# A hybrid two-layer decoder step on eight cores: four changes of order and one split, in attention, first trunk and sliding layer

## What was changed

Five things are done. In groups 1 and 3 of the latent attention the first page step moves from behind the group's first maxima to ahead of them. The last pair of heads is divided one head at a time. The first output product of trunk 0 makes all products of the high weights by the high source first, then those of the low weights, and waits for the weights' high part where it waited for their low part. In trunk 0's loop the row's high part on ScalarE stands before the cast of slab f+3, and the row's low part on GpSimd before that slab's low part. In the sliding layer, VectorE takes `maximum(1)` behind `normalise(0)`, and `normalise(1)` ahead of `few_maximum`.

```diff
-    def product_high(self, out, n, k, x_hi, start):
+    def product_high(self, out, n, k, x_hi, high, start):
         hi, lo = (part[:, n % self.RING, k * P:(k + 1) * P] for part in (self.hi, self.lo))
-        self.nc.tensor.matmul(out, lo, x_hi, start=start, stop=False)
-        return self.nc.tensor.matmul(out, hi, x_hi, start=False, stop=False)
+        return self.nc.tensor.matmul(out, hi if high else lo, x_hi, start=start, stop=False)
...
                         if g:
                             keys(g)
+                        if g % 2:
+                            sample_x[g][0]()
                         for hh in range(HG):
                             maxima(g, hh)
-                            if sample_x[g][hh] is not None:
+                            if sample_x[g][hh] is not None and (hh or g % 2 == 0):
                                 sample_x[g][hh]()
...
+                    def normalised_even(j):
+                        dve.wait_ge(pv_out, 2 * j + 1)
+                        a = pvs[:, 2 * j % 3, :]
+                        ch.link(V.tensor_copy(rd[0:DV, :], a[DV:P, :]))
+                        ch.link(V.reciprocal(rd[0:DV, :], rd[0:DV, :]))
+                        V.tensor_tensor(mix[0:DV, 4 + j, 0:LT], a[0:DV, :], rd[0:DV, :], ALU.mult)
+
+                    def normalised_odd(j):
+                        dve.wait_ge(pv_out, 2 * j + 2)
+                        b = pvs[:, (2 * j + 1) % 3, :]
+                        ch.link(V.reciprocal(rd[DV:P, :], b[0:DV, :]))
+                        V.tensor_tensor(mix[DV:P, 4 + j, 0:LT], b[DV:P, :], rd[DV:P, :], ALU.mult)
...
                     normalised(6)
                     sample_turned()
-                    normalised(7)
+                    normalised_even(7)
+                    normalised_odd(7)
                     sample_end()
...
                             for f in range(KF):
-                                parts.low(pool, "G", s_gu[layer] + f + RING)
                                 pool.wait_ge(a_hi_done, f + 1)
                                 nc.gpsimd.tensor_tensor(a_lo[:, f, :], rows[:, f % 3, :], a_hi[:, f, :].bitcast(F32), ALU.subtract).then_inc(a_done, 1)
+                                parts.low(pool, "G", s_gu[layer] + f + RING)
...
-                            if split and m == 0:
-                                pe.wait_ge(parts.lo_done["D"], 1)
-                            elif m % per_out == 0:
+                            if m % per_out == 0 and not (split and m == 0):
                                 (parts if split else stream).open(pe, i)
                             if split and m == 0:
+                                pe.wait_ge(parts.hi_done, 1)
                                 for g, (k0, k1) in enumerate(SRC):
                                     pe.wait_ge(src_hi_done, g + 1)
                                     for k in range(k0, k1):
                                         if k == kout // 2:
-                                            pe.wait_ge(parts.lo_done["D"], 2)
-                                        parts.product_high(out[:, 0:n], i, k, src_hi[:, k, :], k == 0)
+                                            pe.wait_ge(parts.hi_done, 2)
+                                        parts.product_high(out[:, 0:n], i, k, src_hi[:, k, :], True, k == 0)
+                                for k in range(kout):
+                                    if k % (kout // 2) == 0:
+                                        pe.wait_ge(parts.lo_done["D"], k * 2 // kout + 1)
+                                    parts.product_high(out[:, 0:n], i, k, src_hi[:, k, :], False, False)
...
                             if split:
+                                row_high(f)
                                 parts.high(act, s_gu[layer] + f + RING)
-                                row_high(f)
...
                     rotated(10)
-                    maximum(1)
                     rotated(11)
                     few_queries()
                     normalise(0)
+                    maximum(1)
                     maximum(2)
+                    normalise(1)
                     few_maximum()
-                    normalise(1)
                     turned(0)
```

## The computation

```python
def mla_sample_attn(...):      # one new token against 8192 cached positions, in pages of 128
    s_past = einsum(q_lat, past_ckv) + einsum(q_rope, past_kr)
    p = softmax(concat([s_past, s_new]));  o_lat = einsum(p, past_ckv) + ...
def mla_prompt_attn(...):      # causal softmax(q k) v, 16 heads
def swa_prompt_attn(...):      # window 128, softmax with a sink per head
def conv_ffn(h, buf, w_gate, w_up, conv_w, conv_b, w_down):
    g = h @ w_gate;  u = h @ w_up
    c = conv_b + sum(conv_w[j] * gp[:, j:j + t] for j in range(3))
    return (gelu(c) * u) @ w_down
# layer: x = x + mix @ w_out;  x = x + conv_ffn(rmsnorm(x))
```

## Baseline

| | before |
|---|---|
| time, median of 3 runs | 990.54 us (989.52 to 994.57) |
| profiled execution, its own time | 998.02 us |
| its span (slowest core, core 3) | 996.2 us |
| TensorE matmul busy | 947.6 us, 95% |
| VectorE busy | 561.5 us, 56% |
| ScalarE busy | 352.1 us, 35% |
| GpSimd busy | 237.5 us, 24% |
| spans of cores 0 to 7 | 981.3, 973.7, 991.8, 996.2, 980.9, 982.0, 979.9, 979.0 us |
| granted TensorE clock of cores 0 to 7 | 0.941, 0.949, 0.895, 0.892, 0.945, 0.944, 0.947, 0.949 |

### Its profile

One profiled execution on the slowest core, in us unless ns is written; L12 is line 12 of the kernel. 1 busy time (PEld: TensorE's weight loads), 2 busy tenths in 40 slices (PEclk: granted clock), 3 DMA queues, 4 the chain that ended last, 5 costly groups with the idle time before them and its releaser, 6 DMA issues. The chain is left out here.

```text
span 996.2 us, 15092 instructions; the slowest of 8 cores (973.7 to 996.2 us)
## 1 busy us (share of the span) xinstructions
PE 947.6 (95%) x6123; PEld 802.0 (80%) x6123; DVE 561.5 (56%) x1052; ACT 352.1 (35%) x704; POOL 237.5 (24%) x173
## 2 busy tenths in 40 slices
PE   6999999999999999999899999999999979999996
PEld 2666877776576576576699999999998849999996
DVE  1397958488758877760365788885233461433301
ACT  1343523443313323325355555555330232322200
POOL 0104730145332001110035455554440000000000
PEclk9998888799999999999978888888889877888888
DMA  9921118122122103221166344444553613667674
GB/s 211 273 68 41 58 47 243 44 64 65 43 64 64 43 4 123 87 86 61 37 186 230 138 165 167 166 143 146 160 183 123 180 43 136 246 229 243 234 241 135
DMA packets 38733, 129.99 MB, mean 130 GB/s; under 512 B 7488, under 2 KB 18532, under 8 KB 31272
## 3 DMA queue, kind: packets, MB, share of 16 engines
q1 hardware_dynamic: 32776, 111.20, 35.1%
q0 software_dynamic: 5888, 17.83, 5.8%
HBM read 127.35 MB, written 1.09 MB: 129 GB/s over the span
## 5 line engine op out<-in xcount | busy, mean ns | idle before, releaser
L193 POOL TENSOR_TENSOR sb_trunk_weights_lo<-sb_stream_raw,sb_trunk_weights_hi 128x384 fp32r<-128x384 f32 (+1 forms) x45 | 102.9, 2287 | 180.1 <-ACT sb_trunk_weights_hi L172 180.0
L1021 PE MATMUL ps_bank<-sb_queries,sb_s_powers 97*128 97x260 f32 (+5 forms) x512 | 137.6, 385 | 7.4 <-ACT sb_s_powers L1166 3.8
L1021 PEld LDWEIGHTS ps_bank<-sb_queries,sb_s_powers 97*128 97x128 f32 (+1 forms) x512 | 88.7, 190 | 38.1 <-issue 15.4
L193 DVE TENSOR_TENSOR sb_trunk_weights_lo<-sb_stream_raw,sb_trunk_weights_hi 128x1536 fp32r<-128x1536 f32 (+2 forms) x45 | 72.9, 1622 | 63.0 <-ACT sb_trunk_weights_hi L172 62.9
L210 PE MATMUL ps_bank<-sb_trunk_h_hi,sb_trunk_weights_lo 128*128 128x262 f32 x352 | 107.5, 305 | 0.0
L211 PE MATMUL ps_bank<-sb_trunk_h_hi,sb_trunk_weights_hi 128*128 128x262 f32 x352 | 107.0, 304 | 0.0
L212 PE MATMUL ps_bank<-sb_trunk_h_lo,sb_trunk_weights_hi 128*128 128x262 f32 x352 | 107.0, 304 | 0.0
L380 POOL DMA_INDIRECT sb_stream_raw<-cache_T,sb_page_rows x64 | 69.6, 1087 | 132.0 <-PE ps_bank L947 63.1
L1657 PE MATMUL ps_bank<-sb_trunk_h,sb_stream_raw 128*128 128x132 f32 x704 | 95.7, 309 | 0.0
L1657 PEld LDWEIGHTS ps_bank<-sb_trunk_h,sb_stream_raw 128*128 128x128 f32 x704 | 95.5, 223 | 0.0
L172 ACT CAST sb_trunk_weights_hi<-sb_stream_raw 128x2048 fp32r<-128x2048 f32 (+2 forms) x45 | 73.6, 1637 | 29.1 <-PE ps_bank L212 27.9
(11 more groups left out here) (411 smaller groups left out, 1809.9 us busy)
## 6 DMA issues: line engine op xcount, KB each, us to landing
sb_stream_raw<-f_w_gu SPq DMA_DIRECT2D x44, 1024.0 KB, 5.7
sb_stream_raw<-f_w_down SPq DMA_DIRECT2D x32, 704.0 KB, 4.2
sb_stream_raw<-e_w_out SPq DMA_DIRECT2D x8, 768.0 KB, 7.4
sb_stream_raw<-o_w_in SPq DMA_DIRECT2D x6, 1024.0 KB, 5.7
sb_stream_raw<-o_w_out SPq DMA_DIRECT2D x4, 1024.0 KB, 6.1
sb_e_w_in<-e_w_in SPq DMA_DIRECT2D x2, 1536.0 KB, 15.4
sb_e_w_in<-e_w_in SPq DMA_DIRECT2D x8, 256.0 KB, 8.9
sb_x_chunk<-x SPq DMA_DIRECT2D x2, 1024.0 KB, 14.7
```

What stands on the lines that cost most here:

```text
L193: where.tensor_tensor(self.lo[:, n % self.RING, cols], self.stream.raw[:, n % SLOTS, cols], self.hi[:, n % self.RING, cols].bitcast(F32), ...
L1021: mm = MM(out[:, c0:LT], kaug[0:rows, hh, kb * P:(kb + 1) * P], qaug[0:rows, h, c0:LT], start=True, stop=kb < 5)
```

## A guess before measuring

With the slowest core's TensorE busy 95% of the span, changes pay only where it waits. Terms +6 - 1.1 - 1.0 + 0 + 1.2 = +5 us gave 994.5 us, allowing for some clock won back; 8 in 10 between 987.5 and 1000.5.

## Measured

Run time went up by 0.79%.

The changed kernel took 998.99 us (median of 10 runs) against 991.97 us for the kernel before in the same measurement: the ratio is 1.0079, with a 95% interval of 1.006 to 1.0098. It became about 7 us slower. The two profiled executions themselves took 998.02 us before, more than any of the ten timed ones (987.04 to 995.54 us), and 997.7 us after; one pair of executions doesn't show the difference, the stages do.

What follows compares the result with a forecast made beforehand.

Steps and rivals of the forecast that it cites:

- The slab's cast comes 1.04 us later in each turn: First trunk's gate and up loop: ScalarE's slab copy stands behind the row product and the row's cast, 1.04 us later.
- Moving GpSimd's low part of the row gives 0.45 us back: Same loop: GpSimd's a_lo (0.92 us) leaves the stretch where VectorE's second conv tap runs; estimated 0.45 us back.
- The turn grows by 0.6 us: Same loop: 0.6 us over 19 turns, some 11 us; TensorE's slab lead and an earlier last a_lo take half: +6.
- way to "not slower": First trunk's loop: extra time stays inside TensorE's lead on the lowest-clock core, small gains remain, ending at 989 us.
- Page steps ahead of the first maxima of two groups: -1.1: Latent attention: the page step ahead of two maxima fills part of three 3.8 us waits on key copies: -1.1 us.
- The last two heads divided apart: -1.0: Way into the trunk: two short copies and one product of 0.42 us are taken out: -1.0 us.
- Products of the high weights first in the first output product: 0: First output product: its 4.6 us wait ends earlier, but high products run at ScalarE's source-splitting pace: 0 net.
- New order of VectorE's maxima in the sliding layer: +1.2: Sliding layer: the maximum at 796.00 moves behind other work; its exponentials and ScalarE's later work come later: +1.2 us.
- clock that might be won back: Where TensorE waits, some clock may be won back; given as the reason for taking 994.5 us.

## Looking back

### Why the prediction was right in direction and main cause, and where its sizes were off

**The main cause.** The kernel became 0.79% slower (998.99 against 991.97 us, ratio 1.006 to 1.0098) because in the first trunk's gate and up loop ScalarE now casts the finished row before it casts the weight slab that is three ahead. The row waits for the gelu and for VectorE's product, so the slab's cast starts 1.31 us behind the gelu's start and not 0.33. VectorE goes through its work in order: it makes the slab's low part before the next conv taps, and the next gelu needs the taps. So the delay goes once round the chain gelu, row, casts, low part, taps, gelu (the ring), and the turn grew from 6.32 us (6.35 and 6.36 on cores 2 and 3) to 6.97 us on every core. The changed kernel with only these two ScalarE lines in the old order had turns of 6.32 us again and took 0.9973 times (0.9949 to 0.9997) as long as the kernel before; the kernel before with the loop's two new orders alone took 1.0112 times as long (1.0066 to 1.0157).

**Step by step.**
- *The slab's cast comes 1.04 us later in each turn.* Right: with ScalarE's order alone the turn was 7.30 us, 0.98 more than 6.32.
- *Moving GpSimd's low part of the row gives 0.45 us back.* Mechanism half right, size off: it gave 0.33 (7.30 against 6.97). It comes from the second tap, which took 0.85 us beside this operation and 0.49 without. In the changed loop GpSimd does it in 0.65 us while ScalarE casts the slab and no low part of the weights runs. GpSimd's new order without ScalarE's gave nothing in the turn (6.32 us), as the operation then stood beside VectorE's low part and took 2.02 us.
- *The turn grows by 0.6 us, which is some 11 us over the loop; about half is taken up by split slabs in stock and by an earlier last low part, so +6.* The turn was right (0.65). The half was not: what is hidden depends on the core's clock. From one slab's first product to the next one's, TensorE took 5.84 us at a granted clock of 1.00 and 6.45 us at 0.82. On the six cores at 1.00 it was thus faster than the ring's 6.32 us. Its stock of split slabs was used up after some ten slabs in the kernel before and after some five in the changed one, and from then on TensorE waited for the ring in each turn (core 0 before had 11 such waits, up to 0.3 us). So nothing was left to hide a longer turn: their loop rose from 134 to at least 147 us, +13, and behind it only some 0.9 us came back: the wait of 4.2 us for the last low part went, but waits of 1.2 and 2.1 us for the next slabs' low parts came. On cores 2 and 3, at 0.82, TensorE had been slower than the ring and never waited in the loop; there 141.9 us became 147.0, +5.1. So the +6 lay near the two slow cores' cost by luck: what was hidden there was hidden by their clock, and no last low part had held them up. The forecast's way to "not slower", that TensorE's lead on the core with the lowest clock hides all of the ring's extra time, did not come true: 6.97 us a turn is more than the 6.45 us of these cores.
- *The sum was made for the slowest core alone.* After the change all cores go through the loop at the ring's pace, and cores that had been some 15 us ahead of the slowest (median span 981.1 against 996.2 us in the profiled execution) ended close to it (992.0 against 995.9 us). The time rose by 7.0 us, between what the loop and the MLP behind it cost the two slow cores (+5.3) and the median core (208.3 to 220.4 us, +12.1). With the other terms as measured below, the median core's sum is 12.1 - 1.0 - 1.5 + 0.6 + 1.1 = +11.3 us, and the median span rose by 10.9; medians of stages need not add up exactly.
- *Page steps ahead of the first maxima of two groups: -1.1.* The waits on the key copies fell from 3.8 to 2.4 us. Of these 1.4 us 1.0 counts, near the forecast: from the end of the key products to the second head's maxima it was 5.82 and 5.60 us before and 5.23 us in both groups after. The page steps had covered other short waits where they stood.
- *The last two heads divided apart: -1.0.* The size was low: from the last head's copy to the trunk's first cast 4.63 us became 3.12, -1.5.
- *Products of the high weights first in the first output product: 0.* It was a small loss: this product ended 9.78 us behind that cast and not 9.18 (medians; 8.4 to 9.4 over the cores before, 8.9 to 10.2 after). It starts earlier, but then waits for ScalarE's casts of the source, and the low products, which used to run between, come behind.
- *New order of VectorE's maxima in the sliding layer: +1.2.* Right: +1.1 from the last tile's copy to the second trunk (27.85 to 28.96 us). The second unit's maximum comes later, and its exponentials start after 4.83 us of ScalarE idle in place of 1.16.

These four smaller terms are read from the two traces; no run had one of them alone.

The predicted 994.5 us was 4.5 us under the measured 998.99, with the range up to 1000.5. Of this, 1.4 us is the start (it counted from 990.54 us, and the kernel before took 991.97), and some 1 us was taken off for clock that might be won back; the rest, some 2 us, is the undersized term, the first trunk's loop.

The conv taps' long duration has a page: the Trainium skill, "SBUF — State Buffer", section "SBUF: two separate sides", says that VectorE and GpSimd share a port pair: whichever starts first holds it for its whole instruction while the other blocks, and VectorE needs it, among other cases, for an instruction with two inputs in SBUF beside a GpSimd instruction that reads SBUF. The traces agree: the first tap took 1.50 us beside GpSimd's 2.84 us part of the slab and ended 0.30 us behind it, and a second tap with nothing of GpSimd beside it took 0.49 us.

How the median of 7.0 us divides between the core clocks of single executions is left open: a trace of only one execution of each kernel was taken there, and the one of the kernel before, with two cores at 0.82, was slower than each of the ten timed executions. Where the runs with parts of the change were made, all cores of the kernel before had 0.965 to 0.980 over the whole span; there the two new orders of the loop alone cost 1.12% (0.66 to 1.57), some 11 us, near the +12.1 of the median core.

### What to carry to other kernels

Where several engines each go through a loop in program order, look for the chain that goes round once per turn and add it up; an engine that idles half the time can still set the pace, and moving one operation ahead of another delays the other by the moved operation's waits too, not only by its duration (0.41 us of cast cost 0.98 us a turn). Two orders that look like one change are best tried apart: GpSimd's new order alone left the turn at 6.32 us and cut the wait of 4.2 us behind the loop to 1.3 and 1.4 us, while ScalarE's alone cost 0.98 us a turn and left that wait at 4.5 us. And a forecast for the slowest core has to ask whether the faster cores, slowed by the same ring, catch up with it.

### What the runs showed of the hardware that was not expected

- GpSimd's subtraction over 262 columns took 0.65, 0.93 or 2.02 us, and the one over 512 columns 2.84 or 1.46 us, depending on which VectorE operation stood beside it. Reordering GpSimd's two operations alone left their sum behind the slab's cast almost as it was (3.77 and 3.48 us), and the turn at 6.32 us.
- Core 3's granted clock in the loop was 0.82 with TensorE busy all the time and 1.00 with TensorE waiting 10% of it (107.88 of 120 us busy), each in one execution. Cores 0 and 1, on the same die, had 1.00 in the loop before. Whether the waits brought the clock back on core 3 was not tested.
